# Mixer levels: key turns and second value inputs in half groups behind six level products, decay sums singly behind four others

### What is the reference?

```python
def rwkv7_scan(r, decay, k, v, kk, a, state0, emit):
    def step(S, inp):
        w_t, k_t, v_t, kk_t, a_t = inp[:5]
        S = (S * w_t[:, :, None, :]
             - jnp.einsum('bhvk,bhk->bhv', S, kk_t)[..., None] * (kk_t * a_t)[:, :, None, :]
             + v_t[..., None] * k_t[:, :, None, :])
        return S, (jnp.einsum('bhvk,bhk->bhv', S, inp[5]) if emit else None)
    ...
    S, o = lax.scan(step, state0, xs)

def rwkv7_mixer(b_lat, b_ctx, rw, need_ctx_out):
    lat = rwkv7_inputs(bidir_token_shift(b_lat, rw['mu']), rw)
    ctx = rwkv7_inputs(bidir_token_shift(b_ctx, rw['mu']), rw)
    ...
    for d in range(2):
        ...
        S_c, o_c = rwkv7_scan(*seq(ctx), S0, emit=need_ctx_out)
        _, o_l = rwkv7_scan(*seq(lat), S_c, emit=True)
        o_lat = o_lat + rev(o_l)
```

### What was edited?

The key turns of either kind (s = 0 and 1), formerly whole behind products 2 and 3, go in halves behind 2, 3 and 4, 5. The second value inputs, formerly whole behind 5, go in halves behind 6 and 7. The four decay sums of the next pass, formerly behind 4, 6 and (two) 7, go singly behind 5, 6, 8 and 9. ScalarE's evictions and exponentials move to the steps in which their inputs are now complete.

```diff
--- before.py
+++ after.py
@@ -1240,12 +1240,12 @@
                             decays(x.next(), [1])
                         if not first:
                             deviation_squares(x.last())
-                    elif k in (2, 3):
-                        turned_keys(x, k - 2)
-                    elif k == 5:
+                    elif k in (3, 5):
+                        turned_keys(x, k // 2 - 1)
+                    elif k == 7:
                         value_inputs(x, 1)
-                    if k in (4, 6, 7) and not last:
-                        exponentials(x.next(), {4: (0,), 6: (1,), 7: (2, 3)}[k])
+                    if k in (5, 6, 8, 9) and not last:
+                        exponentials(x.next(), ({5: 0, 6: 1, 8: 2, 9: 3}[k],))
                     if k == 7 and not last:
                         key_squares(x.next())
                     if k >= NT_DVE - 2:
@@ -1861,43 +1861,44 @@
                         turn_last(x, k - NT_DVE, last)
                     else:
                         update(x, k, last)
-                    if k in (2, 3):
-                        turned_keys(x, k - 2)
-                    elif k == 4 and not first:
+                    if 2 <= k < 6:
+                        turned_keys(x, k // 2 - 1, (2 * (k % 2), 2 * (k % 2) + 1))
+                    if k == 4 and not first:
                         variance(x.last())
-                    elif k == 5:
-                        value_inputs(x, 1)
+                    elif k in (6, 7):
+                        value_inputs(x, 1, (2 * (k % 2), 2 * (k % 2) + 1))
                     elif k == 8:
                         bonus(x, first)
                         kept_states(x, 0, last)
                     elif k == 9 and not last:
                         key_norm(x.next())
-                    if k in (4, 6, 7) and not last:
-                        for n in {4: (0,), 6: (1,), 7: (2, 3)}[k]:
-                            decay_sums(x.next(), n)
+                    if k in (5, 6, 8, 9) and not last:
+                        decay_sums(x.next(), {5: 0, 6: 1, 8: 2, 9: 3}[k])
                 update(x, NS - 2, last)
                 update(x, NS - 1, last)
 
-            def turned_keys(x, s):
-
-                for c in range(4):
+            def turned_keys(x, s, cs):
+
+                for c in cs:
                     for r in range(2):
                         d = (s + r) % 2
                         t, q = place(d, 2 * c + s)
                         mm = pe.matmul(ps[q, KEYB[s], c * P:(c + 1) * P], R["kx"][:, d, t, 0, q], ident[:, :], start=True, stop=True)
-                mm.then_inc(W["so_ps"], 1)
-
-            def value_inputs(x, b):
+                if c == 3:
+                    mm.then_inc(W["so_ps"], 1)
+
+            def value_inputs(x, b, js=range(4)):
 
                 if b == 0:
                     pe.wait_ge(W["sc"], x.n(NSC, 2))
-                for j in range(4 * b, 4 * b + 4):
+                for j in [4 * b + i for i in js]:
                     for h in range(2):
                         for d in range(2):
                             t, q = place(d, j)
                             o = (2 * (j % 4) + h) * HD
                             mm = pe.matmul(ps[q, VALB[b], o:o + HD], scores_at(j)[q, h, 1, :], R["vt"][q, t, half(h)], start=True, stop=True)
-                mm.then_inc(W["so_ps"], 1)
+                if j == 4 * b + 3:
+                    mm.then_inc(W["so_ps"], 1)
 
             def solutions(x, p):
 
```

### What did one profiled run look like?

One profiled execution on the slowest core, in us unless ns is written; L12 is line 12 of the kernel. 1 busy time (PEld: TensorE's weight loads), 2 busy tenths in 40 slices (PEclk: granted clock), 3 DMA queues, 4 the chain that ended last, 5 costly groups with the idle time before them and its releaser, 6 DMA issues.

```text
span 3071.8 us, 56681 instructions
## 1 busy us (share of the span) xinstructions
PE 2916.8 (95%) x24302; PEld 2407.3 (78%) x24302; DVE 2081.7 (68%) x2378; ACT 1253.7 (41%) x1569; POOL 331.0 (11%) x550
## 2 busy tenths in 40 slices
PE   5899999977999979999999999999889999999999
PEld 2488888735888868888888888899667888888887
DVE  3587776566778756787877878679865555555554
ACT  2322221156565634444434443366344434334342
POOL 1000000002344310112121221000000000000000
PEclk9799999988999989999999999999989999999999
DMA  9986887694000037688888888455245666565653
GB/s 319 350 294 219 304 315 276 232 376 156 25 16 25 16 72 237 224 286 303 286 286 292 287 287 299 171 181 188 74 137 156 201 194 190 192 188 187 191 186 126
DMA packets 306041, 640.77 MB, mean 209 GB/s; under 512 B 19035, under 2 KB 23937, under 8 KB 303585
## 3 DMA queue, kind: packets, MB, share of 16 engines
q1 hardware_dynamic: 269280, 529.94, 51.4%
q0 software_dynamic: 28384, 94.76, 9.2%
q10 hardware_dynamic: 8128, 12.46, 1.1%
HBM read 623.55 MB, written 13.40 MB: 207 GB/s over the span
## 4 chain that ended last, share of the span: by engine, by line
PE 75%; DMA 9%; DVE 9%; issue 5%; ACT 2%; POOL 0%; ACTq 0%; SPq 0%; DVEq 0%; POOLq 0%
PE ps L470 41%; PE ps L509 12%; PE ps L511 6%; DMA line<-in_ada_w_dram 3%; DMA raw<-in_ada_w_dram 3%; PE ps L1791 3%; DVE line L2139 2%; PE ps L489 2%; DMA late<-in_ada_w_dram 2%; DVE split_lo L447 1%; PE ps L2664 1%; PE ps L407 1%; PE ps L1913 1%; PE ps L1694 1%; PE ps L3216 1%
## 5 line engine op out<-in xcount | busy, mean ns | idle before, releaser
L447 DVE TENSOR_TENSOR split_lo<-raw,split_hi 128x2048 fp32r<-128x2048 f32 (+1 forms) x372 | 849.3, 2285 | 465.7 <-ACT split_hi L435 458.2
L435 ACT ACTIVATE split_hi<-raw 128x2048 fp32r<-128x2048 f32 x368 | 701.0, 1911 | 1077.5 <-PE ps L470 761.3
L509 PE MATMUL ps<-xa,split_hi 128*128 128x512 f32 x2048 | 722.6, 398 | 4.2 <-ACT xa L668 4.2
L511 PE MATMUL ps<-xa,split_lo 128*128 128x256 f32 x2048 | 573.1, 280 | 0.0
L509 PEld LDWEIGHTS ps<-xa,split_hi 128*128 128x128 f32 x2048 | 385.9, 188 | 98.9 <-ACT xa L668 4.5
L511 PEld LDWEIGHTS ps<-xa,split_lo 128*128 128x128 f32 x2048 | 387.3, 189 | 0.2
L470 PE MATMUL ps<-split_hi,hT_hi 128*128 128x512 f32 x992 | 387.1, 390 | 0.0
L470 PE MATMUL ps<-split_hi,hT_lo 128*128 128x512 f32 x992 | 386.0, 389 | 0.0
L470 PE MATMUL ps<-split_lo,hT_hi 128*128 128x512 f32 x992 | 386.0, 389 | 0.0
L470 PEld LDWEIGHTS ps<-split_hi,hT_hi 128*128 128x128 f32 x992 | 186.2, 188 | 40.2 <-issue 1.8
L470 PEld LDWEIGHTS ps<-split_hi,hT_lo 128*128 128x128 f32 x992 | 186.2, 188 | 38.9
(11 more groups left out here) (439 smaller groups left out, 4466.3 us busy)
## 6 DMA issues: line engine op xcount, KB each, us to landing
raw<-in_mlp_w_dram SPq DMA_DIRECT2D x256, 1024.0 KB, 5.6
raw<-in_ada_w_dram SPq DMA_DIRECT2D x64, 1024.0 KB, 8.8
raw<-in_mix_in_w_dram SPq DMA_DIRECT2D x48, 1024.0 KB, 5.8
raw<-in_conv_pw_w_dram SPq DMA_DIRECT2D x48, 1024.0 KB, 5.6
gate<-in_ada_w_dram SPq DMA_DIRECT2D x172, 256.0 KB, 5.0
line<-in_ada_w_dram POOLq DMA_DIRECT2D x171, 256.0 KB, 4.8
late<-in_ada_w_dram POOLq DMA_DIRECT2D x85, 256.0 KB, 4.9
tmpa<-in_ada_w_dram SPq DMA_DIRECT2D x84, 256.0 KB, 4.9
```

The costliest lines, as they stand in the source:

```text
L435: nc.scalar.activation(split_hi[:, c, :, 0:n], raw[:, c, :, 0:n], ACT.Copy).then_inc(hi_done, 1)
L447: nc.vector.tensor_tensor(split_lo[:, c, :, 0:n], raw[:, c, :, 0:n], split_hi[:, c, :, 0:n], ALU.subtract).then_inc(lo_done, 1)
L509: pe.matmul(ps[:, base + j, :], split_hi[:, c, kk, j * P:(j + 1) * P], both, start=(k == 0), stop=False, skip_group_check=True)
L511: mm = pe.matmul(ps[:, base + j, 0:SEQ], split_lo[:, c, kk, j * P:(j + 1) * P], xa_hi[:, k, :], start=False, stop=(k == KT - 1), skip_grou ...
```

### How long did it take before?

| what | value |
|---|---|
| time, median of 3 (lowest to highest) | 3073.42 us (3067.15 to 3073.47) |
| profiled execution: time, span | 3073.63 us, 3071.8 us |
| TensorE matmuls busy | 2916.8 us (95%) |
| VectorE, ScalarE busy | 2081.7 us (68%), 1253.7 us (41%) |
| mean granted TensorE clock | 0.977 of full |
| first and last level product (L1791) start | 754.6 us, 1123.6 us |

### What did the forecast say?

The prediction took TensorE's own instruction stream to bound the level stretch. Tile-shape trips (2.7 us) and ScalarE's late exponentials (2.1 us) summed to +4.8 us, taken as +4, or 3077 us, with 3070 us if faster and 3082 us if clearly slower.

### Faster or slower?

About level: a run takes 0.28% more time than it did.

The changed kernel takes 3081.25 us (median of 16 runs, 3071.96 to 3087.3), the kernel before in the same comparison 3072.18 us (median of 16). The ratio is 1.0028, 95% interval 1.0018 to 1.0039: slower by about 8.6 us (5.5 to 12). The forecast was +4 us, or 3077 us, with 3070 and 3082 us named for the cases in which it would come out faster or clearly slower. The measured time lies between these two, but the difference is twice the one forecast.

The account below looks back on a forecast made before the run.

Parts of the forecast that it names:

- it would come out faster: Level stretch: a half-filled level lets VectorE run ahead, shortening the stretch by 0.5 us a pass, to 3070 us.
- thin fillers would hide nothing: Level stretch: products waited for VectorE's transposes only 4.5 us over eight passes, so spreading fillers has almost nothing to hide.
- a change of tile form costs time: TensorE's level stretch: one trip out of the 64x64 tiling and back costs about 0.34 us.
- How many changes of form there are: Fillers behind level products: seven trips out of 64x64 a pass before, eight after, adding 8 x 0.34 = 2.7 us.
- ScalarE's last exponentials would delay the last product: End of the levels: exponentials ahead of the last turned eviction make a 0.3 us wait in seven passes, 2.1 us.
- part of the sum would hide behind other waits: Whole kernel: the terms sum to +4.8 us, of which part hides behind other waits, leaving +4 us.
- The prediction's way to a clearly slower kernel: Late exponentials push square roots and solution evictions into the scan, another 0.55 us in seven passes, giving 3082 us.

Follow-up runs that it names:

- two trials: The changed kernel with step 8's decay sum ahead of the bonus, ratio 1.0028; the same with key turns whole and last exponentials early, 1.0017.

### Why the prediction had the causes and was short on their sizes

The change made the kernel slower by 8.6 us (ratio 1.0028, 1.0018 to 1.0039). The main cause is TensorE's own stream: each steady pass changes its tile form (the size of the weight tiles: 64x64, 128x64 or 128x128) four times more between its third level product (product 2, counted from 0) and the turning of the last two, and that stretch takes 17.24 us instead of 16.60. Over seven passes this is 4.3 us (the first has 0.45). The second cause is ScalarE's order: the next pass's last exponentials now stand between its copies of the two turned halves, and the last of twelve products waits for the second copy, 0.47 us in each of seven passes, 3.3 us. The two make 7.6 us; the rest lies within the interval. The forecast was 4 us.

**That thin fillers would hide nothing** was right. The prediction read from the waits that level products hardly ever wait for VectorE (4.5 us in all passes, 3.9 of it ahead of the second product of a pass, where it had placed it). They wait 4.0 us in the changed kernel. A level product with half a group behind it starts its successor sooner by just what was taken away: the steps behind products 2 and 3 are each 0.43 us shorter, and the work comes back behind 4 and 5, at 0.59 us for each half against 0.51 for half of a whole group.

**That a change of tile form costs time** was right, at about 0.16 us each. In the changed kernel a decay sum takes 0.64 us behind 64x64 work or key turns (128x64 weights) and 0.45 us behind other 128x128 work; a product takes 1.08 us behind another form and 0.93 behind its own. The Trainium skill, in TensorEngine Tiling (Array Packing), Key Properties, says that changing the tiling mode, not only the tile, drains TensorE. The traces agree with a loss at each such change: the two differences are 0.15 and 0.19 us, at a granted clock of 1.0, the level of 2.4 GHz. Whether it is a drain they do not show.

**How many changes of form there are was the step that failed.** The prediction added one trip a pass out of the 64x64 form of the level products and back, seven before and eight after, at 0.34 us, and so took all work of 128 rows as one form. Key turns load 128x64 weights, and they are a form of their own: behind them the variance takes 0.63 us, as behind a level product, and the decay sum 0.64, as behind one. A pass has 14 changes before (two each behind products 2, 3, 4, 6, 7, 8 and 9) and 18 after (2, 2, 3, 3, 2, 0, 4 and 2 behind products 2 to 9), four more and not two. Measured per pass: 0.64 us, not 0.34. The first pass has no variance, three changes more, and 0.45 us. In the changed kernel with one decay sum moved from behind the kept states to between bonus and kept states, two changes fewer with the same number of groups, the product behind them took 0.93 us instead of 1.08, and the stretch 17.11 us instead of 17.24. The expected gain was 0.32; the other 0.2 us is the moved sum, at 0.66 and not at the 0.45 that it takes behind other 128x128 work. Its weights came only 0.12 us behind a ScalarE eviction; that the sum was still waiting for that eviction is an inference. With the key turns whole as well, again two changes fewer, the stretch took 16.80. Halved value inputs are of the products' own form and cost nothing: 2 x 0.47 us against 0.93.

**That ScalarE's last exponentials would delay the last product** was right, its size was not: 0.3 us forecast, 0.47 measured. The exponentials push the eviction back by 0.53 us, as forecast, but the pair grew by 0.47, so the slack was 0.06 us and not 0.2. The prediction put the second product of the pair halfway through a timeline piece of 2.06 us, which reaches to the end of its last matmul; in the chain the pair takes 1.89 us, so the second is due 0.95 us after the first. This cause was shown both ways, in the traces. With the exponentials moved ahead of both evictions the pair took 1.98 us again, and the kernel 1.0017 of before instead of 1.0028; with the late exponentials alone put into the kernel before, the pair took 2.44 us and the kernel 1.0010 of before. The intervals of these times overlap (1.0001 to 1.0033 and 0.9997 to 1.0024), so they agree with the traces but prove nothing alone.

**That part of the sum would hide behind other waits** was wrong. The prediction's terms came to 4.8 us, and it took 4. Nothing of it hid: in every steady pass the stretch grew by all of 0.64 us, four changes at 0.16, and the pair by the push of the eviction less 0.06. The prediction's way to a clearly slower kernel, late exponentials that also push the scan, gave 3082 us, and the kernel took 3081.25. That it came so near is chance: what lies outside the two stretches differs by -0.35 to +0.30 us from pass to pass, with no steady sign, where the clock is the same, and not by the 0.55 us that this way would need.

**The clock is not the cause.** The differences of 0.64 and 0.47 us stand in passes at a granted clock of 1.0. In the profiled execution of the changed kernel the granted clock is at half for 10.2 us in the scan of one pass, which costs that execution about 4.5 us. The changed kernel with the sum between bonus and kept states had two such stretches in its profile and a ratio of only 1.0013. The kernel before with late exponentials had one and 1.0010. One such stretch more in each execution would lower its mean granted clock by about 0.0017 (half of 10.2 us in 3083, an estimate). Averaged over the timed runs the clock is 0.9771 for the changed kernel, and 0.9769 and 0.9763 for the kernel before on two chips. Whether the changed order makes the dips more frequent stays open: there is one trace of each kernel.

**With the causes taken back**, that is key turns whole, the moved decay sum between bonus and kept states and the exponentials early, while the value inputs stay halved and the sums single, the kernel took 1.0000 (0.9988 to 1.0012) of the time before. The late decay sum still cost its 0.2 us a pass there, 1.1 us in all, which the interval includes.

### What carries over to other kernels?

Where TensorE's stream has no idle time, spreading fillers has nothing to hide, so count what the move adds: every neighbour pair of different weight tile, 128x128, 128x64 and 64x64 each for itself, cost about 0.16 us here. Before work is moved forward to save such a change, look at what frees its bank: two trials that saved some 0.33 us a pass waited some 0.6 for an eviction. On an engine that empties banks in program order, keep short side work from between two evictions that a chain waits for. Here ScalarE had been idle for 3.0 us ahead of the first of them, and the same exponentials cost nothing there.

### What did the hardware show that was not expected?

Key turns and ordinary 128-row matmuls do not share a form: a decay sum takes 0.64 us behind key turns and 0.45 behind a variance matmul, and the variance takes 0.63 us right behind either key turns or 64x64 products. The granted clock fell to half for 10.2 us in the middle of the mixer in four of eight profiled kernels (five times in all), each time in a scan, and the pass took 4 to 5 us longer. In the 10.2 us before each fall TensorE was busy for 8.0 to 8.9 us. That alone does not tell the cases apart: in the same piece of its fourth pass the kernel before had 8.5 us busy and kept its clock. What brings the fall on was not found.
